# Branch over the further expert rounds taken before the last lot instead of after it

### What is the reference?

```python
g_sel = argmax(uf @ w_group + b_group)                  # one of 4 groups
top_p, top_i = top_k(softmax(elog_of_group), 2)         # two of its 8 experts
h = silu(x @ w_gate[e]) * (x @ w_up[e])                 # for every expert e
y = sum_e combine[:, e] * (h @ w_down[e])
h_residual = h_residual + y                             # then RMSNorm of the next sub-layer
```

### Which lines change?

The lot functions take the list of lots that they run. The first seven lots stand ahead of the branch on each of the three engines, and the last lot of the main round stands in both arms. The picking of the last lot's tokens still belongs to the seventh lot. The loads that SyncE issues and its own branch are as they were.

```diff
--- before.py
+++ after.py
@@ -488,6 +488,12 @@
             nc.scalar.activation(by_depth(1), bank[3][:, :].rearrange("s (d k) -> s d k", k=KD),
                                  ACT.Copy).then_inc(q.xt1_ready, 1)
 
+        def act_lots(act, q, it0, some):
+            for g in some:
+                if g == 0:
+                    act_tokens(act, q, it0)
+                act_lot(act, q, g, it0 + g)
+
         def act_lot(act, q, g, it):
             q.up_done(act, g, it)
             nc.scalar.activation(sil, bank[0][:, 0:FE], ACT.Silu).then_inc(q.silu_ready, 1)
@@ -641,13 +647,14 @@
                 V.tensor_tensor(xg[:, ks, :], bank[2 + hf][:, :].rearrange("p (k s) -> p k s", k=4),
                                 gain[:, ks].unsqueeze(2).broadcast_to([P, 4, P]), ALU.mult).then_inc(q.x_ready, 1)
 
-        def dve_lots(dve, V, q, it0):
-
-            dve_tokens(dve, V, q, it0)
-            dve_turned(dve, V, q, 0, it0)
-            pick(dve, V, q, it0 + 1)
-            for g in range(LOTS):
+        def dve_lots(dve, V, q, it0, some):
+
+            for g in some:
                 it = it0 + g
+                if g == 0:
+                    dve_tokens(dve, V, q, it0)
+                    dve_turned(dve, V, q, 0, it0)
+                    pick(dve, V, q, it0 + 1)
                 dve.wait_ge(q.silu_ready, it + 1)
                 V.tensor_tensor(hs, sil, bank[0][:, FE:2 * FE], ALU.mult).then_inc(q.hs_ready, 1)
                 if g + 1 < LOTS:
@@ -700,12 +707,13 @@
                                               xt[:, (4 * hf + k) * P:(4 * hf + k + 1) * P], ident)
                 ins.then_inc(q.x_moved, 1)
 
-        def pe_lots(pe, q, it0):
-
-            pe_tokens(pe, q, it0)
-            pe_turn_tokens(pe, q, it0)
-            for g in range(LOTS):
+        def pe_lots(pe, q, it0, some):
+
+            for g in some:
                 it = it0 + g
+                if g == 0:
+                    pe_tokens(pe, q, it0)
+                    pe_turn_tokens(pe, q, it0)
                 ws = []
                 for e in range(LOT):
                     q.landed(pe, g, e, it)
@@ -982,19 +990,15 @@
                 act.wait_ge(sem("gap_ready"), l + 1)
                 nc.scalar.activation(st[:, 12:14], st[:, 10:12], ACT.Exp).then_inc(sem("gapexp_ready"), 1)
 
-                def lots(q, it0):
-                    act_tokens(act, q, it0)
-                    for g in range(LOTS):
-                        act_lot(act, q, g, it0 + g)
-
-                lots(main[l], LOTS * l)
+                act_lots(act, main[l], LOTS * l, range(LOTS - 1))
                 act.wait_ge(sem("rounds_known"), l + 1)
                 r_end = act.value_load(nrounds[0:1, 0:1], min_val=1, max_val=ROUNDS)
                 with act.If(r_end > 1):
+                    act_lots(act, main[l], LOTS * l, range(LOTS - 1, LOTS))
                     with act.Fori(1, r_end) as r:
-                        lots(more[l], (r - 1) * LOTS)
+                        act_lots(act, more[l], (r - 1) * LOTS, range(LOTS))
                 with act.Else():
-                    act.nop()
+                    act_lots(act, main[l], LOTS * l, range(LOTS - 1, LOTS))
             norm_half(2 * DEPTH)
 
 
@@ -1166,17 +1170,19 @@
                 place(dve, V, step)
                 pick(dve, V, main[l], LOTS * l)
                 count_rounds(dve, V, l, step)
-                dve_lots(dve, V, main[l], LOTS * l)
+                dve_lots(dve, V, main[l], LOTS * l, range(LOTS - 1))
                 dve.wait_ge(sem("rounds_known"), l + 1)
                 r_end = dve.value_load(nrounds[0:1, 0:1], min_val=1, max_val=ROUNDS)
                 with dve.If(r_end > 1):
+                    dve_lots(dve, V, main[l], LOTS * l, range(LOTS - 1, LOTS))
                     with dve.Fori(1, r_end) as r:
                         next_round(dve, V, l, r)
                         pick(dve, V, more[l], (r - 1) * LOTS)
-                        dve_lots(dve, V, more[l], (r - 1) * LOTS)
+                        dve_lots(dve, V, more[l], (r - 1) * LOTS, range(LOTS))
                         dve.wait_ge(more[l].added, r * (LOTS * 4))
                     V.memset(st[:, 9:10], 0.0).then_inc(sem("experts_added"), 1)
                 with dve.Else():
+                    dve_lots(dve, V, main[l], LOTS * l, range(LOTS - 1, LOTS))
                     dve.wait_ge(main[l].added, LOTS * (l + 1) * 4)
                     V.memset(st[:, 9:10], 0.0).then_inc(sem("experts_added"), 1)
 
@@ -1435,17 +1441,18 @@
                 for b in range(8):
                     pe.wait_ge(B.free[b], upto[l][b])
 
-                pe_lots(pe, main[l], LOTS * l)
+                pe_lots(pe, main[l], LOTS * l, range(LOTS - 1))
                 pe.wait_ge(sem("rounds_known"), l + 1)
                 r_end = pe.value_load(nrounds[0:1, 0:1], min_val=1, max_val=ROUNDS)
                 with pe.If(r_end > 1):
+                    pe_lots(pe, main[l], LOTS * l, range(LOTS - 1, LOTS))
                     pe.sem_inc(more[l].up_freed, 1)
                     pe.sem_inc(more[l].down_freed, 1)
                     pe.wait_ge(main[l].added, LOTS * (l + 1) * 4)
                     with pe.Fori(1, r_end) as r:
-                        pe_lots(pe, more[l], (r - 1) * LOTS)
+                        pe_lots(pe, more[l], (r - 1) * LOTS, range(LOTS))
                 with pe.Else():
-                    pe.nop()
+                    pe_lots(pe, main[l], LOTS * l, range(LOTS - 1, LOTS))
                 pe.wait_ge(sem("experts_added"), l + 1)
 
 # ---- launch: one core; numpy only lays the data out ----
```

### What did one profiled run look like?

One profiled execution on the slowest core, in us unless ns is written; L12 is line 12 of the kernel. 1 busy time (PEld: TensorE's weight loads), 2 busy tenths in 40 slices (PEclk: granted clock), 3 DMA queues, 4 the chain that ended last, 5 costly groups with the idle time before them and its releaser, 6 DMA issues.

```text
span 765.6 us, 8194 instructions
## 1 busy us (share of the span) xinstructions
PE 615.4 (80%) x3276; PEld 319.3 (42%) x3276; DVE 260.7 (34%) x739; ACT 121.6 (16%) x276; POOL 10.8 (1%) x12
## 2 busy tenths in 40 slices
PE   5997796999776955964999987996999685875953
PEld 4886444434322312311876845445433231322311
DVE  2237614544404404212100038305444422403304
ACT  2026603100100100101100036303101000100101
POOL 1030000000000000000000000000000000000000
PEclk9999999999978989878899997798999888987977
DMA  9993296099999999999844350493199999999991
GB/s 363 422 377 137 77 418 274 5 412 416 422 413 417 420 414 418 418 416 427 318 173 157 117 212 1 151 393 116 64 421 415 419 416 415 420 416 417 418 379 58
DMA packets 41199, 240.42 MB, mean 314 GB/s; under 512 B 3792, under 2 KB 3984, under 8 KB 22976
## 3 DMA queue, kind: packets, MB, share of 16 engines
q1 hardware_dynamic: 39296, 233.09, 75.2%
q0 software_dynamic: 1600, 6.32, 2.2%
q10 hardware_dynamic: 256, 0.37, 0.2%
HBM read 238.69 MB, written 4.22 MB: 317 GB/s over the span
## 4 chain that ended last, share of the span: by engine, by line
PE 48%; DMA 21%; SPq 18%; DVE 8%; issue 3%; ACT 2%; DVEq 0%; ACTq 0%
PE bank L1204 27%; DMA ring<-in_up 20%; PE bank L677 17%; SPq L768 13%; SPq L774 5%; PE bank L1220 2%; DVE ring L1113 1%; DVE u L1025 1%; DMA h<-in_x 1%; ACT u L898 1%; DVE ring L1131 0%; PE bank L1366 0%; PE bank L699 0%; ACT ring L951 0%; DVE ring L1142 0%
## 5 line engine op out<-in xcount | busy, mean ns | idle before, releaser
L677 PE MATMUL bank<-ring,uT 128*32 128x512 f32 x1024 | 133.7, 681 | 82.9 <-DMA ring<-in_up 82.0
L677 PEld LDWEIGHTS bank<-ring,uT 128*32 128x32 f32 x1024 | 38.6, 124 | 175.4 <-issue 175.4
L1204 PE MATMUL bank<-uT,ring 128*128 128x256 f32 x400 | 87.5, 381 | 0.0
L1204 PEld LDWEIGHTS bank<-uT,ring 128*128 128x128 f32 x400 | 76.3, 191 | 10.8 <-issue 0.6
L652 DVE TENSOR_TENSOR silhs<-silhs,bank 128x256 f32<-128x256 f32 x16 | 6.7, 422 | 209.0 <-ACT silhs L493 209.0
L677 PE MATMUL bank<-uT,wT 128*128 128x512 f32 x128 | 63.0, 615 | 0.2
L677 PE MATMUL bank<-u,sel 128*128 128x512 f32 x128 | 59.2, 605 | 1.6 <-DVE sel L616 1.6
L677 PE MATMUL bank<-ring,hT 128*32 128x512 f32 x512 | 58.3, 595 | 1.0 <-DVE hT L656 1.0
L1204 PE MATMUL bank<-ring,u 128*128 128x512 f32 x128 | 55.5, 594 | 0.0
L493 ACT ACTIVATE silhs<-bank 128x256 f32<-128x256 f32 x16 | 6.1, 384 | 287.6 <-PE bank L677 287.6
L668 DVE TENSOR_TENSOR h<-h,bank 128x512 f32<-128x512 f32 x64 | 44.0, 688 | 16.3 <-PE bank L677 16.3
(11 more groups left out here) (135 smaller groups left out, 518.9 us busy)
## 6 DMA issues: line engine op xcount, KB each, us to landing
ring<-in_gate SPq DMA_DIRECT2D x64, 1024.0 KB, 20.4
ring<-in_up SPq DMA_DIRECT2D x64, 1024.0 KB, 20.6
ring<-in_down SPq DMA_DIRECT2D x64, 1024.0 KB, 23.1
ring<-in_stream SPq DMA_DIRECT2D x12, 2048.0 KB, 25.6
bias_rows<-short_rows POOLq DMA_DIRECT2D x2, 1536.0 KB, 28.8
ring<-in_stream SPq DMA_DIRECT2D x2, 1024.0 KB, 8.4
ring<-bias_rows POOLq DMA_DIRECT2D x2, 1024.0 KB, 16.5
h<-in_x SPq DMA_DIRECT2D x2, 512.0 KB, 4.4
```

Source lines behind the costliest of these rows:

```text
L677: return nc.tensor.matmul(o, lhsT, rhs, start=start, stop=stop, **kw)
L1204: return carry(nc.tensor.matmul(o, lhsT, rhs, start=start, stop=stop, **kw))
```

### What were the times without the change?

| what | value |
| --- | --- |
| time, median of 3 runs | 767.5 us (764.32 to 769.1) |
| the profiled execution: own time / span | 767.51 us / 765.6 us |
| granted TensorE clock, mean | 0.91 |
| PE / PEld / DVE / ACT busy | 615.4 / 319.3 / 260.7 / 121.6 us |
| HBM read | 238.69 MB, 317 GB/s over the span |

### Did it help?

Change in run time: -1.1%.

The kernel with the change took 758.83 us (median of 6 runs, 757.43 to 759.92); the kernel before took 768.15 us (6 runs, 764.32 to 769.1). The ratio is 0.9885, with a 95% interval of 0.9862 to 0.9908: 9.3 us less. A later set of runs gave 758.84 against 767.65 us, ratio 0.9887, 0.9848 to 0.9926.

What follows compares the result with a forecast made beforehand. Both expert stages were taken as bound by weight loads, only work after the last weights counting at their ends. Minus 6.14 minus 2.80 plus about 0.15 per layer gives minus 8.6; less 0.4, 767.5 - 8.2 = 759.3 us, range 756.0 to 764.0.

Steps and rivals of the forecast that it cites:

- the fetch of the code: VectorE's jump to the else arm after the last add: its instruction fetch costs 6.14 us in layer 0, 2.80 in layer 1.
- the fetch queues behind the streamed weights: Layer 0's stage end: the jump's instruction fetch queues behind streamed weights, hence 6.14 us against 2.80 in layer 1.
- the doubtful step: Before the last lot: TensorE's moved jump, if 6.14 us, just fits its 7.57 and 7.40 us waits for up weights.
- The way by which it might have ended at 771 us: Last lots: TensorE's jump takes some 13 us, 12 us lost against 8.6 won; chance of slower by over 1% 0.06.
- TensorE as waiting for ScalarE's tile: After layer 0's stage end: ScalarE waits for VectorE's memset, TensorE for ScalarE's normalised tile; no size given.
- the same sum: Gain from VectorE's gaps at both stage ends: minus 6.14 minus 2.80, plus about 0.15 per layer, is minus 8.6 us.
- The full sum: Both stage ends together: minus 6.14 minus 2.80, plus about 0.15 per layer, is minus 8.6 us.
- The allowance of 0.15 us per layer: Between last add and memset: about 0.15 us stays in each layer for the wait on the adds.
- the 0.4 us for imperfect hiding: Whole kernel: 0.4 us kept back from the 8.6 us gain for imperfect hiding, leaving 8.2 us.

### Why was the prediction right, and what it left out?

The forecast was 759.3 us, in a range of 756 to 764, and 758.8 us was measured. The gain was forecast at 8.2 us and measured at 9.3 us; that the times lie closer together than the gains is luck, since the forecast started from 767.5 us and the kernel before has a median of 768.15 us over all its runs.

**The main cause.** After the last add into h, VectorE used to read the round count and jump over the code for rounds that these inputs don't need, some 170 VectorE operations and the waits between them, counted in the kernel. That left VectorE idle for 6.14 us in layer 0 and 2.80 us in layer 1, on the path that ends each stage. The change puts the jump into time in which VectorE waits for the last lot anyway (16.97 us idle there), and both gaps are gone: the memset that ends the stage follows the last add 6.09 and 2.74 us sooner, 8.83 us in the profiled executions, of 9.3 us between the medians. With VectorE's branch moved alone the kernel took 760.7 against 768.6 us; with the other two engines' branches moved alone, 768.1 us. That is shown.

**What in the jump costs.** The forecast took it to be the fetch of the code. With the arm cut to a memset and the read, compare and branch left in place, the gaps fell to 0.47 and 0.21 us, and the kernel took 762.0 us: it is the distance. The DMA record shows the fetch. In all eight gaps of VectorE that the long jump made in four kernels, one packet started on an instruction queue (q14), and the memset came 1.8 to 2.4 us after it; with the short arm, and with the jump moved, no such packet lay between the last add and the memset. The Trainium skill, in "Runtime: NRT & Kernel Launch", section "Instruction fetch mechanics", says that a taken branch whose target isn't in the current two-page window "forces a DMA fetch of the target page before execution can continue". The trace agrees, with that packet in the gap. ScalarE, whose arm holds 24 operations, lost only 0.61 us at the same branch; how long an arm must be before the jump costs more was not tried.

**Why layer 0 cost more.** The forecast said that the fetch queues behind the streamed weights. With the stream held back until the jump was over, layer 0's gap was 3.61 us, beside 3.74 us in layer 1 of that execution. So about 2.5 us of the 6.14 were load. The DMA record says where they went: q14's packet started 3.6 to 4.2 us after the last add in three kernels with weights streaming (417 GB/s in the kernel before), and 1.0 to 1.3 us after it in the quiet gaps. The kernel with the stream held back ran once, and the quiet gap itself ranged from 2.80 to 3.74 us over the kernels.

**TensorE's jump fits into its wait.** This was the doubtful step, and it held: with the jump moved, TensorE's last lot in layer 0 still started when the weights landed, after 7.17 to 8.25 us of idle time in four executions that had it moved (7.57 us before), always with the weights as releaser. With the jump after the lot TensorE stood idle for up to 7.43 us, so it was close. The way by which it might have ended at 771 us, a jump of 13 us, did not occur. (That way spoke of 128 matmuls in the last lot; the trace has 106.)

**What was missed.** The prediction read TensorE as waiting for ScalarE's tile at the start of layer 1. That is right for the kernel before:

```profile
365.42 3.46 PE L1220 MATMUL bank<-con,u 128*128 128x128 f32 x16 [10.07 <-ACT u L898]
```

But it priced TensorE's jump only where it was going, not where it stood, hidden behind VectorE's. With VectorE's branch moved alone, TensorE began layer 1 3.45 us later after the last add than with all moved (7.40 against 3.95 us), 3.55 us after ScalarE's tile was ready. Had the change left TensorE out, the same sum, 6.14 us for layer 0, would have been too large: by 3.45 us in that execution, the slowest of its four, and by 1.9 us between the medians of 760.7 and 758.8 us, which come from two sets of runs with overlapping intervals. The full sum came out because both were moved.

**The sizes.** The allowance of 0.15 us per layer was 0.06 us, and the 0.4 us for imperfect hiding were not needed. The first profile also showed 1.79 us less between the first transposes of layer 1 and the end of its mixer, with the clock in a part of it at 0.95 instead of 0.84. No part of that is shown to be the change's: with only TensorE's and ScalarE's branches moved, which gained nothing, the same stretch took 149.41 us, against 149.33 and 150.32 us in two executions of the changed kernel and 151.12 us before. The 16 transposes of the changed kernel took 2.60 us in one of the two and 3.65 us in the other. That idle time has a price is shown: matmuls whose result nobody uses, put into the gap, brought 768.1 down to 765.5 us, with the gap as long as before. How much of the change's gain comes this way stays open; 9.3 less 8.83 us leaves about half a microsecond, below what these runs resolve.

### What carries over to other kernels?

A loop that is almost never entered still has its price where the code jumps over it. Read the idle time marked "issue" behind the last useful operation, and take the branch where the engine waits for something else anyway, if its condition is known by then. Or keep the code that is jumped over short. Do it on every engine that the next stage needs: the second-longest jump is hidden behind the longest and shows only once that is gone.

### What did the runs show of the hardware?

- A jump over some 170 operations and their waits held VectorE for 2.80 to 3.74 us while almost nothing was streamed, and for 5.67 to 6.14 us while weights came in at about 417 GB/s; a jump over an arm with nothing but a memset took under 0.5 us, ScalarE's over 24 operations 0.61 us.
- VectorE's long jump came with one packet on an instruction queue. It started 3.6 to 4.2 us after the last add under load and 1.0 to 1.3 us after it otherwise, and the next operation followed 1.8 to 2.4 us later in both cases.
- TensorE's first matmul behind its far jump came 5.86 and 7.43 us after its last one in two kernels, under the same load, 1.57 and 3.55 us after its input was ready.
- After a gap of 10 us TensorE's 16 transposes took 3.46 to 3.65 us, at a granted clock of 0.50 to 0.54; after a gap of 4 us they took 2.60 us once (clock 0.77) and 3.65 us once (0.50); with matmuls run in the gap, 2.02 us (1.00).
